# Hybrid decoder step: tap rows in another home with an earlier load, and prompt and constants in several transfers

## The diff under test

The tap rows get columns of `qkv_raw` that nothing else uses from the experts' start to the convolution, and `hst` and the squares' scratch output move to make room. Their load for the next layer is issued with the gain, during the last experts, and needs no wait. TensorE transposes them behind the fourth tile. The prompt comes in four transfers with a semaphore each, the identity in one of its own behind the first of them, and the other constants behind the first weight slot; each engine waits for what it uses next.

```diff
-        hst = [qkv_raw[:, D * (3 + i):D * (3 + i) + D] for i in range(2)]
+        hst = [qkv_raw[:, 2560 + D * i:2560 + D * i + D] for i in range(2)]
+        state_rows = qkv_raw[0:28, 4608:4608 + CCH]
...
-        state_rows = proj_raw[0:28, 0:CCH]
...
-        junk1, junk2 = qkv_raw[:, 2 * D:3 * D], qkv_raw[:, 2 * D:3 * D]
+        junk1, junk2 = work[:, 0:D], qkv_raw[:, 2 * D:3 * D]
...
             sp.wait_ge(small_set, 1)
-            sp.dma_start(x[:, 0:NP, :], ins["x_prompt"].rearrange("b (t p) d -> p (b t) d", p=128)).then_inc(x_loaded, 16)
-            sp.dma_start(x[0:NS, NP, :], ins["x_sample"].rearrange("b s d -> (b s) d")).then_inc(x_loaded, 16)
-            sp.dma_start(consts[:, :], c_dram).then_inc(consts_loaded, 16)
-
+            for t in range(NP):
+                sp.dma_start(x[:, t, :], ins["x_prompt"].rearrange("b (t p) d -> t p (b d)", p=128)[t]).then_inc(x_loaded[t], 16)
+                if t == 0:
+                    sp.dma_start(consts[:, 0:128], c_dram[:, 0:128]).then_inc(ident_loaded, 16)
+            sp.dma_start(x[0:NS, NP, :], ins["x_sample"].rearrange("b s d -> (b s) d")).then_inc(x_loaded[NP], 16)
...
             gain_load(0)
             conv_loads(0)
-            for n in range(3):
+            stream(0, 0)
+            sp.dma_start(consts[:, 128:NCONST], c_dram[:, 128:NCONST]).then_inc(consts_loaded, 16)
+            for n in range(1, 3):
                 stream(0, n)
...
                 if L + 1 < DEPTH:
                     gain_load(L + 1)
+                    conv_loads(L + 1)
                     for n, e in ((0, NE - 4), (1, NE - 2)):
...
                 if L + 1 < DEPTH:
                     stream(L + 1, 2)
-                    sp.wait_ge(got_used, L * NT + 1)
-                    conv_loads(L + 1)
...
-            act.wait_ge(x_loaded, 32)
...
                         if L:
                             act.wait_ge(got_used, (L - 1) * NT + t + 1)
+                        else:
+                            act.wait_ge(x_loaded[t], 16)
...
-            pe.wait_ge(consts_loaded, 16)
+            pe.wait_ge(ident_loaded, 16)
...
-                pe.wait_ge(taps_loaded, L * 32 + 32)
-                bank, done = job(("tapsT",))
-                for c in range(NCT):
-                    mm = tr(bank[:, 28 * c:28 * c + 28], state_rows[:, 128 * c:128 * c + 128])
-                mm.then_inc(done, 1)
-
                 for t in range(NT):
...
+                    if t == NT - 2:
+                        pe.wait_ge(taps_loaded, L * 32 + 32)
+                        bank, done = job(("tapsT",))
+                        for c in range(NCT):
+                            mm = tr(bank[:, 28 * c:28 * c + 28], state_rows[:, 128 * c:128 * c + 128])
+                        mm.then_inc(done, 1)
                 after(("norm1", NT - 1, 1))
+                if L == 0:
+                    pe.wait_ge(consts_loaded, 16)
...
-            dve.wait_ge(consts_loaded, 16)
-            dve.wait_ge(x_loaded, 32)
...
                 enter(L, normed)
+                if L == 0:
+                    dve.wait_ge(consts_loaded, 16)
```

More of the change, by code:

```diff
@@ L427, in build @@
         consts_loaded = lasting("consts_loaded")
-        x_loaded = lasting("x_loaded")
+        ident_loaded = lasting("ident_loaded")
+        x_loaded = [lasting(f"x_loaded{t}") for t in range(NT)]
         zeros_ready = lasting("zeros_ready")
```

## The program it belongs to

```python
def short_conv(x_new, buf, w):
    t = x_new.shape[1]
    xp = jnp.concatenate([buf.astype(x_new.dtype), x_new], axis=1)
    out = xp[:, 0:t] * w[0]
    for j in range(1, CONV_W):
        out = out + xp[:, j:j + t] * w[j]
    return jax.nn.silu(out), xp[:, -(CONV_W - 1):]

def decoder_layer(x, pos0, kbuf, vbuf, conv_buf, s0, norm1_g, w_in, ...):
    h = rmsnorm(x, norm1_g)
    au, av, bq, bk, bv, cq, ck, cv, cz, cb, ca = split_cols(h @ w_in)
    out_a, a_rows = chunk_mlp(au, av, a_vnorm_g, a_ws, a_bs)
    ...
    out_b = dilated_attention_blocked(q, k_all, v_all, q_idx).reshape(bx, t, B_W)
    qkv, conv_state = short_conv(jnp.concatenate([cq, ck, cv], axis=-1), conv_buf, c_conv_w)
    ...
    x = x + jnp.concatenate([out_a, out_b, out_c], axis=-1) @ w_out
    x = x + hier_moe(rmsnorm(x, norm2_g), w_group, w_router, w1, w3, w2)
    return x, (...)
```

## The kernel as it stood

| what | value |
|---|---|
| time, median of 3 runs | 1858.31 us (1849.74 to 1858.53) |
| the profiled execution, its span | 1860.5 us |
| TensorE busy | 1548.5 us, 83% of the span |
| VectorE busy | 625.8 us, 34% |
| ScalarE busy | 400.1 us, 22% |
| bytes moved by DMA | 337.22 MB, mean 181 GB/s |
| layer 0, first convolution matmul | 27.58 us from the start |
| last expert matmul of layer 0 to first convolution matmul of layer 1 | 902.3 to 945.63 us |

### Its profile

One profiled execution on the slowest core, in us unless ns is written; L12 is line 12 of the kernel. 1 busy time (PEld: TensorE's weight loads), 2 busy tenths in 40 slices (PEclk: granted clock), 3 DMA queues, 4 the chain that ended last, 5 costly groups with the idle time before them and its releaser, 6 DMA issues. The chain is left out here.

```text
span 1860.5 us, 31290 instructions
## 1 busy us (share of the span) xinstructions
PE 1548.5 (83%) x12952; PEld 1018.5 (55%) x12952; DVE 625.8 (34%) x1625; ACT 400.1 (22%) x967; POOL 147.8 (8%) x185
## 2 busy tenths in 40 slices
PE   6999978887979798788389999788879797988782
PEld 3475656776545554445244765666765454554451
DVE  2442245665322311111244431556653133110114
ACT  4212032231511111111222211233215111111112
POOL 0000000000000122221000000000000001222210
PEclk9999898897889799999789999888868897999996
DMA  7140120002691599999700410200026826999994
GB/s 287 47 147 2 59 97 2 1 2 80 199 351 68 212 381 392 396 399 400 270 31 17 148 61 6 91 1 2 2 80 225 324 94 226 387 387 398 400 396 185
DMA packets 107115, 337.22 MB, mean 181 GB/s; under 512 B 33660, under 2 KB 57468, under 8 KB 82284
## 3 DMA queue, kind: packets, MB, share of 16 engines
q1 hardware_dynamic: 87708, 305.80, 44.0%
q0 software_dynamic: 12464, 25.92, 4.0%
q10 hardware_dynamic: 6816, 3.67, 0.7%
HBM read 313.25 MB, written 37.80 MB: 189 GB/s over the span
## 5 line engine op out<-in xcount | busy, mean ns | idle before, releaser
L1659 PE MATMUL bank<-ring,proj_raw 128*64 128x256 f32 x1536 | 198.9, 413 | 47.2 <-DMA ring<-in_w 45.5
L1403 PE MATMUL bank<-ring,hT_raw 128*128 128x384 f32 (+2 forms) x768 | 229.3, 462 | 0.0
L1403 PEld LDWEIGHTS bank<-ring,hT_raw 128*128 128x128 f32 x768 | 149.0, 195 | 78.0 <-issue 4.8
L1659 PEld LDWEIGHTS bank<-ring,proj_raw 128*64 128x64 f32 x1536 | 125.2, 143 | 106.2 <-issue 60.0
L2302 DVE TENSOR_TENSOR qkv_raw<-qkv_raw,bank 128x128 f32<-128x128 f32 x64 | 18.4, 287 | 431.1 <-ACT qkv_raw L1073 431.1
L1340 PE MATMUL bank<-hT_raw,ring 128*128 128x512 f32 x288 | 128.7, 600 | 0.0
L1564 PE MATMUL bank<-ring,hT_raw 128*128 128x512 f32 x256 | 113.6, 596 | 0.0
L825 POOL DMA_INDIRECT proj_raw<-h_rows,idx x64 | 60.9, 952 | 656.5 <-DVE idx L1952 385.2
L1119 PE MATMUL bank<-work 64*64 64x64 f32 (+1 forms) x1608 | 71.8, 253 | 37.6 <-DVE work L1804 26.2
L1679 PE MATMUL bank<-ring,proj_raw 128*64 128x512 f32 x384 | 92.9, 604 | 1.3 <-issue 1.3
L1119 PEld LDWEIGHTS bank<-work 64*64 64x64 f32 (+1 forms) x1608 | 65.4, 165 | 46.9 <-DVE work L1804 29.4
(11 more groups left out here) (323 smaller groups left out, 2157.8 us busy)
## 6 DMA issues: line engine op xcount, KB each, us to landing
ring<-in_w SPq DMA_DIRECT2D x144, 1024.0 KB, 23.6
work<-in_w SPq DMA_DIRECT2D x32, 1024.0 KB, 21.3
proj_raw<-in_w SPq DMA_DIRECT2D x16, 1024.0 KB, 29.8
ring<-in_w_in SPq DMA_DIRECT2D x10, 1536.0 KB, 16.8
ring<-in_cache_win_k SPq DMA_DIRECT2D x12, 768.0 KB, 5.8
ring<-in_cache_win_v SPq DMA_DIRECT2D x12, 768.0 KB, 6.5
ring<-in_w_out SPq DMA_DIRECT2D x4, 2048.0 KB, 16.7
proj_raw<-y_rows SPq DMA_DIRECT2D x16, 512.0 KB, 7.0
```

Source lines behind the costliest of these rows:

```text
L1403: mm = pe.matmul(bank[0:ROWS[t], 0:w.shape[2]], hT[:, k, 128 * t:128 * t + ROWS[t]], w[:, k, :], start=k == 0, stop=k == KT - 1)
L1659: mm = pe.matmul(bank[CAP * j:CAP * j + CAP, 0:256].rearrange("p (w f) -> p w f", w=2), rowsT[k % 2][:, CAP * c:CAP * c + CAP], w13[:, :, ...
```

## Timing with the edit

Faster: a run takes 0.5% less time than it did.

| | median | runs | lowest to highest |
|---|---|---|---|
| before | 1858.53 us | 13 | 1849.74 to 1865.8 |
| after | 1850.14 us | 13 | 1842.09 to 1855.71 |

The medians differ by 8.4 us. The ratio is 0.995, with a 95% interval of 0.9931 to 0.9969, so 9.3 us less, 5.8 to 12.8 (the quotient of the two medians is 0.9955). Executions of one and the same kernel lie up to 16 us apart, which is more than the change; stretches of the traces therefore carry most of what follows.

What follows compares the result with a forecast made beforehand. The prediction held that transfers bound the kernel at the program's start and the layer border, while TensorE stands still. Gains of 7 + 4.7, about 11.8 us, turn 1858.3 into 1846.5 us, range 1838 to 1853.

Steps and rivals of the forecast that it cites:

- The border's sum: Border between the layers: tile 0 transposed 8.3 us earlier, less 1.1 for tap transposes behind the fourth tile; net about 7.
- The start's sum: Start of the program: gain of about 5.5 us, less 0.8 for the tap transposes; about 4.7.
- its first term: Start of the program: first prompt tile estimated at 5.3 instead of 10.86, a gain of about 5.5 us.
- the 0.8 for the tap transposes: Start of the program: tap transposes cost 0.8 us, as TensorE had only 0.29 us idle ahead of tile 4.
- the shift lasts to the end: Behind start and border, engine progress releases everything, expert loads too, so the whole shift of about 11.8 us remains.
- The way to a slower time: At the start, late constants make the first convolution start 12 us later, ending at 1863 us; slower 0.05.

## Afterwards

### Why the prediction was right in its direction and size, and where it missed

- **Main cause.** At the border between the layers TensorE waited 27.18 us for the convolution weights, whose load was issued at 918.70, behind the transfers of the joined expert rows (from 908.82) and a weight slot of 1.5 MB (913.80); the DMA engines were busy all the time from 913 to 927. With the load issued earlier, into the new home that this needs, and everything else left, the stretch from the scaling of the first tile to the first convolution matmul fell from 24.60 to 16.29 us, and the kernel took 1849.03 us against 1859.16 (ratio 0.9951, 0.9929 to 0.9974). With the late load and the old place of the tap transposes put back behind the new start, the stretch was 24.17 us, and the kernel took 1854.75. Which of the transfers ahead of the weights cost how much wasn't separated.
- On the order of transfers, the Trainium skill, page "DMA: Bandwidth & Descriptors", section "Queues, rings and completion order", says that each DMA engine consumes the descriptors of a ring in order. This case's trace agrees: issued behind the slot, the weights released TensorE 10.8 us after their issue (918.70 to 929.48); issued among the last experts, at 878.52, they kept nobody waiting.
- **The border's sum**, 8.3 us won and 1.1 given back by the tap transposes behind the fourth tile, about 7 net: right. Measured are 8.31, 1.01 and 7.30. The 7.30 came out the same, to 0.01, with the start put back.
- **The start's sum**, 5.5 us less 0.8, was mis-sized in its first term. The first prompt tile was placed well (predicted 5.3, used at 5.03). But the root of the first tile stands behind the squares of the first two tiles, and the second tile landed later than the sum assumed: its square waited until 8.35, 2.18 us idle. That square came 3.69 us earlier than before (12.04), and 1.02 us in which ScalarE's root had waited for VectorE, held up by the constants, went as well, which the sum had left out. So the first tile was scaled at 11.05 instead of 15.75, 4.70 us earlier and not 5.5, and the first convolution matmul came 3.95 us earlier (23.63 against 27.58), not 4.7; the 0.75 us between agree with the 0.8 for the tap transposes.
- **The sum that the stretches give** is 7.30 + 3.95 = 11.25 us, where 11.8 was predicted. The kernel became 9.3 us faster by the ratio, 5.8 to 12.8, and 8.4 by the medians (1858.53 to 1850.14). 11.25 lies inside the interval; whether the 2 us between are a loss or scatter, these runs don't settle. That the profiled pair differs by as much as 10.0 us is partly luck: 3.00 us of it lie in layer 1 behind the border, where the change does nothing.
- **That the shift lasts to the end** is shown for the border and only made likely for the start. In the medians the start's gain can't be seen: the earlier load with the old start took 1849.03 us, the full change 1850.14. In the traces it is there at the second convolution tile: three executions with the old start reached it at 36.27, 38.65 and 37.91 us, and four with the new one (two of them with the start delayed, the delay taken off; a kernel with extra transposes at the start is left out) at 35.01, 32.88, 35.14 and 31.11, on average 4.1 us earlier. At the last expert group of layer 0 the same executions are on average 2.1 us apart (899.37 to 902.62 against 893.80 to 901.42), which is less than the scatter. A start delayed by 11.74 us made the kernel 9.1 us slower by the median and 11.2 by the ratio, so the layer doesn't take a shift back as a rule. And the start's change alone gave 1854.75 against 1859.16 us (ratio 0.9977, up to 1.0003); at an equal mean clock, by a straight line of time against clock through 132 runs of all the kernels, that is 6.0 us, an estimate good to about 1 us.
- **The clock and the start.** The first pair of traces looked as if the new start paid with the clock: its first convolution tile ran at a mean of 0.75, where before had 1.00. More executions don't bear that out. The first 64 convolution matmuls took 1.53 us in the one profiled execution of before and 2.79 in two other executions with the old start; with the new start they took 2.79, 2.76 and 2.79 us in three executions and 1.53 in a fourth.
- The Trainium skill, page "TensorE: Matmul & The Clock Gate", section "HAM oscillation — how this bites in real kernels", says that a pause in the matmuls lets the clock fall back, so that the next burst begins slow. The trace agrees at the border: behind 19.27 us without a matmul the eight transposes of the first tile took 1.94 us, where eight of the same kind took 1.15 at the start of the program, and the first 64 convolution matmuls took 2.79 us, against 1.53 at the full clock. The 2.79 stood there before the change too, so this cost is no part of the gain.
- **The way to a slower time**, constants that land too late behind the first weight slot, didn't happen: they landed at about 21.8 us, as predicted, and VectorE's last product of the normalisation, not the constants, released the first convolution matmul after the change. Nor are they last in the queue, as the prediction had it: two weight slots stand behind them, and the zeroing of the expert output rows is issued from GpSimd's queue, at 18.34.

### What to carry to other kernels

Here a load of 18 KB, issued late behind several MB of other transfers, released its reader only 10.8 us after its issue; give such a load a home that is free early, and issue it before the large ones. Once the load is early, put its work into time that the engine already spends idle: the tap transposes, moved right after the last expert, cost the stretch to the first convolution nothing, and 1.01 us behind the fourth tile. When executions of one kernel scatter by more than the change is worth, compare the stretch from a releaser to what it releases (24.60 against 17.30 us, the same in two kernels), and test with a dose, such as a known delay, whether a shift there reaches the end. Before a difference between two traces is put down to the change, look at the same stretch in other executions: the slower first convolution tile (11.38 against 8.69 us) seemed to belong to the new start, until two executions with the old start showed it as well.

### What the runs showed of the hardware that was not expected

The granted clock differs from execution to execution, and the time with it: 52 runs of the kernel before took 1847.36 to 1867.48 us at mean clocks of 0.904 to 0.890, and in the profiles a kernel whose work began 5.9 us later ended 6.8 us earlier at 0.904 against 0.892 of the full clock. The level at which a stretch runs is scattered in the same way: the first 64 convolution matmuls took 1.53 us in some executions and 2.76 to 2.79 in others, with the old start and with the new one.

In the first microseconds the granted clock that the profile shows and the durations disagree: after the change the transposes of the first tile took 1.94 us and those of the third 1.15, and both stretches are given as 1.00 (12.30 to 14.20 and 16.93 to 18.10). There the durations are the safer reading.

The four prompt transfers, issued within 2.3 us, didn't arrive evenly: the first was in use 3.5 us after its issue, and the second 3.3 us after the first. Why the second took so long isn't shown.
